# A chunked delta-rule recurrence: triangular inverses in 32x32 array tiles, the solve in 64x64 tiles, transitions with 64 stationary columns

### What is the reference?

```python
def wkv7_scan(S0, r, decay, kk, b, k, v, reverse, emit):
    xs = tuple(jnp.moveaxis(t, 1, 0) for t in (r, decay, kk, b, k, v))

    def step(S, inp):
        r_t, w_t, kk_t, b_t, k_t, v_t = inp
        sa = jnp.einsum('bhvk,bhk->bhv', S, -kk_t)
        S = S * w_t[:, :, None, :] + sa[..., None] * b_t[:, :, None, :] + v_t[..., None] * k_t[:, :, None, :]
        y = jnp.einsum('bhvk,bhk->bhv', S, r_t) if emit else None
        return S, y

    S, ys = lax.scan(step, S0, xs, reverse=reverse)
    return S, (jnp.moveaxis(ys, 0, 1) if emit else None)
...
    for d, rev in enumerate((False, True)):
        dec_c, b_c, k_c = dirs_c[d]
        S_ctx, yc_d = wkv7_scan(S0, r_c, dec_c, kk_c, b_c, k_c, v_c, rev, update_ctx)
        dec_l, b_l, k_l = dirs_l[d]
        _, y_d = wkv7_scan(S_ctx, r_l, dec_l, kk_l, b_l, k_l, v_l, rev, True)
        y_lat.append(y_d)
```

### Which lines change?

The block-diagonal 128x128 products become products of array tiles. The corner of each 64x64 half comes from two rounds of 32x32 tiles, four positions in turn. The solve is done as a half, the coupling, and the other half, in 64x64 tiles with the two directions in turn. The transitions use 64 stationary columns, and the zero half of the values goes. `Xt` gets two buffers, the mask `corner` and its constant go, the transposes of the row of `x` move from the end of a step to ahead of the second half, and the value products are spread between the rounds. The loads follow new semaphores.

```diff
-                for g, (d, e) in enumerate(groups):
-                    b = bank_d(DG * s + g)
                     for q in range(PAIRS):
-                        u = unit(d, e, q)
-                        mm = pe.matmul(C.psum[:, b, q * CH:(q + 1) * CH], prods[:, u, 0, 0:CH], Xn[:, u, :],
-                                       start=True, stop=True)
-                    mm.then_inc(dg, 1)
...
-                        mm = pe.matmul(C.psum[:, b, q * CH:(q + 1) * CH], Wt[:, u, :], Xt[:, u, :], start=True,
-                                       stop=True)
...
-                        mm = pe.matmul(C.psum[:, b, q * CH:(q + 1) * CH], Wt[:, u, :], W[:, u, :], start=True,
-                                       stop=True)
...
-                        mm = pe.matmul(C.psum[i, b, q * CH:(q + 1) * CH], prods[j, u, 0, i], W[j, u, :], start=True,
-                                       stop=True)
...
-                        mm = pe.matmul(C.psum[i, b, q * CH:(q + 1) * CH], Wt[i, u, i], Cs[i, 4 * e + q, :],
-                                       start=True, stop=True)
...
-                        o = C.psum[:, 6 + n % 2, x * (CH + HD) + z:(x + 1) * (CH + HD)]
-                        pe.matmul(o, W[:, u, :], prods[:, u, 0, CH + z:WA], start=True, stop=False)
-                        mm = pe.matmul(o, Vz[:, PAIRS * d + q, e * CH:(e + 1) * CH], prods[:, u, 1, CH + z:WA],
-                                       start=False, stop=True)
...
+    def near(d, b):
+
+        return 2 * b + d
+
+    def far(d, b):
+
+        return 2 * b + 1 - d
+
+    corners = [(0, 0), (1, 1), (0, 1), (1, 0)]
...
+                values(0)
+                pe.wait_ge(kept, NU * (s + 1))
+                pe.wait_ge(xn_ready, NX * (s + 1))
+                for e in range(2):
                     for q in range(PAIRS):
+                        for d, b in corners:
+                            u, n, f = unit(d, e, q), near(d, b), far(d, b)
+                            mm = pe.matmul(of_corner(C.psum[strip(f), corner_bank[n], :])[:, 4 * e + q, :],
+                                           prods[strip(n), u, 0, strip(f)], Xn[strip(n), u, strip(n)], start=True,
+                                           stop=True)
+                mm.then_inc(corner, 1)
+                values(1)
+                values(2)
+                pe.wait_ge(xt_ready[s % 2], NX * (s // 2 + 1))
+                pe.wait_ge(corner_out, 4 * (s + 1))
...
+                            mm = pe.matmul(of_corner(C.psum[strip(n), inverse_bank[f], :])[:, 4 * e + q, :],
+                                           Wc[strip(f), 4 * e + q, :], Xs[strip(f), u, strip(f)], start=True, stop=True)
+                mm.then_inc(inverse, 1)
+                values(3)
+
+                def eight_products(g, lhsT, rhs, out):
+                    for e in range(2):
+                        for x in range(2):
+                            for d in range(2):
+                                u = unit(d, e, 2 * g + x)
+                                o = C.psum[out(d), solve_bank(g, d), (2 * e + x) * CH:(2 * e + x + 1) * CH]
+                                mm = pe.matmul(o, lhsT(d, u), rhs(d, u), start=True, stop=True)
+                    return mm
+
+                pe.wait_ge(ag_free, ag_of(s, 12))
+                for g in range(2):
+                    pe.wait_ge(inverse_out, 4 * s + (2 if g == 0 else 4))
+                    eight_products(g, lambda d, u: Xs[half(d), u, half(d)], lambda d, u: W[half(d), u, :],
+                                   half).then_inc(first, 1)
+                for g in range(2):
+                    pe.wait_ge(first_act, 2 * s + g + 1)
+                    pe.wait_ge(first_dve, 2 * s + g + 1)
+                    eight_products(g, lambda d, u: prods[half(d), u, 0, half(1 - d)], lambda d, u: W[half(d), u, :],
+                                   lambda d: half(1 - d)).then_inc(coupled, 1)
...
+                for g in range(2):
+                    pe.wait_ge(inverse_out, 4 * (s + 1))
+                    pe.wait_ge(coupled_out, 4 * s + 2 * g + 2)
+                    eight_products(g, lambda d, u: Xs[half(1 - d), u, half(1 - d)], lambda d, u: W[half(1 - d), u, :],
+                                   lambda d: half(1 - d)).then_inc(second, 1)
...
+                        def solution(e, h, stop):
+                            return pe.matmul(outs[e][half(h), :], W[:, us[e], half(h)], prods[:, us[e], 0, CH + z:WA],
+                                             start=True, stop=stop)
+
+                        def values_of(e):
+                            return pe.matmul(outs[e][half(1 - e), :], vs[e], prods[:, us[e], 1, CH + z:WA], start=False,
+                                             stop=True)
+
+                        solution(0, 0, True)
+                        solution(0, 1, False)
+                        solution(1, 0, False)
+                        mm = values_of(0)
...
+                        values_of(1)
+                        mm = solution(1, 1, True)
...
+                dve.wait_ge(corner, s + 1)
+                for d, b in corners:
+                    n, f = near(d, b), far(d, b)
+                    nc.vector.tensor_copy(Wc[strip(f), :, :], of_corner(C.psum[strip(f), corner_bank[n], :]))\
+                        .then_inc(corner_out, 1)
+                dve.wait_ge(inverse, s + 1)
+                for d, b in corners:
+                    n, f = near(d, b), far(d, b)
+                    nc.vector.tensor_scalar(Xt[strip(n), s % 2, 8 * d:8 * d + 8, strip(f)],
+                                            of_corner(C.psum[strip(n), inverse_bank[f], :]), -1.0, None, ALU.mult)\
+                        .then_inc(inverse_out, 1)
```

More of the change, by code:

```diff
@@ L140, in shape_constants @@
     return {"k_mats": c, "k_axial": axial, "k_band": band, "k_keep": keep.astype(np.int32),
-            "k_corner": corner, "k_starts": starts}
+            "k_starts": starts}
 PARAM_ROWS = {}
@@ L1837, in recurrence @@
     W = tile(NU, CH)
-    Xn, Xt = tile(NU, CH), tile(NU, CH)
-    Wt = tile(NU, CH)
+    Xn, Xt = tile(NU, CH), tile(2, NU, CH)
+    Wc = tile(2 * PAIRS, BK)
     AR = tile(2, 2 * PAIRS, WA)
@@ L1842, in recurrence @@
     vals = tile(2, PAIRS, CH)
-    Vz = tile(2 * PAIRS, 2 * CH)
+    V = tile(2 * PAIRS, CH)
     x_row = tile(1, D)[:, 0, :]
@@ L1856, in recurrence @@
     columns += [C.slot(1, 1, P, at=at[0] + x * P)[:, 0, :] for x in range(2)]
[L1857 to L1860, removed]
+    names = ("consts", "zeroed", "eyes", "turned", "cleared", "prod", "kept", "ag", "ag_free", "sg", "sg_free", "eg",
+             "e_val", "e_key", "s_new", "yp", "y_out", "v_ready", "xn_ready", "row_ready", "folded", "column",
+             "corner", "corner_out", "inverse", "inverse_out", "first", "first_act", "first_dve", "coupled",
+             "coupled_out", "second", "second_act", "second_dve")
+    (consts, zeroed, eyes, turned, cleared, prod, kept, ag, ag_free, sg, sg_free, eg,
+     e_val, e_key, s_new, yp, y_out, v_ready, xn_ready, row_ready, folded, column,
+     corner, corner_out, inverse, inverse_out, first, first_act, first_dve, coupled,
+     coupled_out, second, second_act, second_dve) = (C.sem(n) for n in names)
     ada_ready = C.ada_ready
@@ L1897, in half, with strip, of_corner, solve_bank @@
         return slice(64 * e, 64 * e + 64)
+    def strip(n):
+        return slice(BK * n, BK * n + BK)
+    def near(d, b):
[3 more added lines that the diff above has]
+    corners = [(0, 0), (1, 1), (0, 1), (1, 0)]
+    corner_bank = {near(d, b): (0, 1, 4, 5)[n] for n, (d, b) in enumerate(corners)}
+    inverse_bank = {far(d, b): (0, 1, 4, 5)[n] for n, (d, b) in enumerate(corners)}
+    def of_corner(x):
+        return x[:, 0:2 * PAIRS * BK].rearrange("p (u c) -> p u c", c=BK)
+    def solve_bank(g, d):
+        return (0, 4)[g] + d
+    def eight(X, r, d, g):
+        return X[r, 8 * d:8 * d + 8, :].rearrange("p (e q) n -> p e q n", e=2)[:, :, 2 * g:2 * g + 2, :]
+    def solved(r, g, d):
+        return C.psum[r, solve_bank(g, d), :].rearrange("p (e q n) -> p e q n", e=2, q=2)
+    def e_bank(p, e):
+        return (6, 0)[p % 2] + e
+    pairs = [(0, 0), (0, 1), (1, 0), (1, 1)]
     def state(s, d, e):
@@ L1904, in _ @@
         def _(pool):
-            for z in (Vz, SI, Xn, Xt):
+            for z in (SI, Xn, Xt[:, 0], Xt[:, 1]):
                 nc.gpsimd.memset(z, 0.0).then_inc(zeroed, 1)
@@ L1915, in _ @@
             tt = nc.gpsimd.tensor_tensor
-            pool.wait_ge(x_ready, 512)
+            pool.wait_ge(xt_ready[0], NX)
             load(0)
@@ L1948, in values, with inverses @@
                     sp.dma_start(vals[:, d, :, :], v_chunked[cs[d], :, :, :]).then_inc(v_ready, 16)
-            def inverses(s, cs):
+            def inverses(s, cs, X, of, ready):
                 for k in range(CH // BK):
-                    r = slice(BK * k, BK * (k + 1))
                     for d in range(2):
[L1954 to L1958, removed]
```

(198 more changed lines are left out.)

37 lines of the change are left out of this document (8 added, 29 removed).

### Where does the old version spend its time?

How to read it: one execution, slowest core, us unless ns; L and a number is a source line. 1 busy time by engine, 2 the same in 40 slices (tenths; PEclk the granted TensorE clock), 3 DMA queues, 4 the chain that set the end, 5 groups by cost and what they waited for, 6 DMA issues and landing times. The chain is left out here.

```text
span 3578.9 us, 45809 instructions
## 1 busy us (share of the span) xinstructions
PE 3274.2 (91%) x17652; PEld 2587.5 (72%) x17652; DVE 1949.7 (54%) x2824; ACT 1156.5 (32%) x2265; POOL 1561.2 (44%) x1195
## 2 busy tenths in 40 slices
PE   5888999999699999889999999999897999899796
PEld 2666787788598888667788878887674566676465
DVE  3278854545444455587733373338413887665736
ACT  4144432333333333332211021102223664144713
POOL 1114645455143441156666666666551001554332
PEclk9988869999899999899999999999996999999887
DMA  4335536232253442343333333334434321222112
GB/s 166 89 106 165 154 118 185 86 83 83 69 140 98 122 125 65 105 144 94 89 94 100 95 89 100 94 100 104 141 101 119 79 60 50 83 81 59 47 52 72
DMA packets 524317, 358.55 MB, mean 100 GB/s; under 512 B 92497, under 2 KB 477382, under 8 KB 524102
## 3 DMA queue, kind: packets, MB, share of 16 engines
q1 hardware_dynamic: 513446, 325.22, 31.6%
q0 software_dynamic: 4608, 16.78, 1.5%
q10 hardware_dynamic: 6048, 13.63, 1.1%
HBM read 276.85 MB, written 78.18 MB: 99 GB/s over the span
## 5 line engine op out<-in xcount | busy, mean ns | idle before, releaser
L2403 PE MATMUL psum<-place,place 128*128 128x512 f32 x2126 | 862.7, 406 | 80.5 <-POOL place L2381 33.5
L2404 PE MATMUL psum<-place,place 128*128 128x512 f32 x2126 | 843.1, 397 | 0.0
L2405 PE MATMUL psum<-place,place 128*128 128x512 f32 x2126 | 841.0, 396 | 0.0
L2379 POOL CAST place<-place 128x1024 fp32r<-128x1024 f32 (+3 forms) x302 | 304.7, 1009 | 1119.9 <-PE psum L2405 674.8
L2381 POOL TENSOR_TENSOR place<-place,place 128x1024 fp32r<-128x1024 f32 (+3 forms) x302 | 691.3, 2289 | 24.2
L2403 PEld LDWEIGHTS psum<-place,place 128*128 128x128 f32 x2126 | 408.7, 192 | 197.9 <-POOL place L2381 51.8
L2404 PEld LDWEIGHTS psum<-place,place 128*128 128x128 f32 x2126 | 408.9, 192 | 90.3 <-issue 7.5
L2405 PEld LDWEIGHTS psum<-place,place 128*128 128x128 f32 x2126 | 408.3, 192 | 87.6
L659 PE MATMUL psum<-place,place 128*128 128x512 f32 (+1 forms) x712 | 289.0, 406 | 22.1 <-issue 10.5
L660 PE MATMUL psum<-place,place 128*128 128x512 f32 (+1 forms) x712 | 273.7, 384 | 0.0
L661 PE MATMUL psum<-place,place 128*128 128x512 f32 (+1 forms) x712 | 273.5, 384 | 0.0
(11 more groups left out here) (325 smaller groups left out, 5592.1 us busy)
## 6 DMA issues: line engine op xcount, KB each, us to landing
place<-in_w_mlp_up SPq DMA_DIRECT2D x64, 512.0 KB, 4.0
place<-in_w_mlp_down SPq DMA_DIRECT2D x64, 512.0 KB, 3.9
place<-in_w_out SPq DMA_DIRECT2D x48, 512.0 KB, 4.0
chunked<-place SPq DMA_DIRECT2D x64, 320.0 KB, 3.6
place<-in_w_in SPq DMA_DIRECT2D x34, 512.0 KB, 5.8
solve<-in_w_ada POOLq DMA_DIRECT2D x32, 512.0 KB, 6.2
place<-in_lru_w_in SPq DMA_DIRECT2D x32, 512.0 KB, 3.8
place<-in_mla_w_in SPq DMA_DIRECT2D x30, 512.0 KB, 4.2
```

The lines of the kernel that those rows point to most:

```text
L2379: nc.gpsimd.tensor_copy(hi, raw).then_inc(self.w_split, 1)
L2403: pe.matmul(ps, self.w_hi[:, j, k, :], hi, start=(k == 0), stop=False)
L2404: pe.matmul(ps, self.w_hi[:, j, k, :], lo, start=False, stop=False)
L2405: mm = pe.matmul(ps, self.w_lo[:, j, k, :], hi, start=False, stop=(k == kt - 1))
```

### How long did it take before?

| what | value |
| --- | --- |
| time, median of 3 runs | 3577.27 us (3573.75 to 3585.76) |
| the profiled execution's own span | 3578.9 us |
| TensorE busy (products) | 3274.2 us, 91% |
| TensorE loading weights (overlaps) | 2587.5 us, 72% |
| VectorE busy | 1949.7 us, 54% |
| ScalarE busy | 1156.5 us, 32% |
| GpSimd busy | 1561.2 us, 44% |

### What did the forecast say?

The prediction took TensorE to bound the recurrence. Solve 5.3, transitions 7.8, 32x32 records 7.2 and waits 3.5 to 4 made about 24.1 us against 27.9, saving 38 us over ten steps: 3541 us, range 3505 to 3585.

### What happened to the run time?

New time over old: 0.9697, so faster.

The changed kernel takes 3468.04 us (median of 4 runs, 3454.23 to 3473.37) against 3576.05 us before (median of 4 runs, 3573.75 to 3585.76). The ratio is 0.9697, with a 95% interval from 0.9654 to 0.974: 108 us, or 3.0%, faster.

A forecast was written before the change was run, and what follows sets the result against it.

The forecast's parts named there:

- TensorE bounds the recurrence: In a recurrence step TensorE is busy 49.75 of 50.00 us; what leaves its queue leaves the end, unless a wait replaces it.
- The cost before: Per recurrence step before the change: five groups of 32 records, 17.5 us, plus 64 transition records, 10.4; sum 27.9 us.
- The solve at 0.055 us a record: After the change, three groups of 64x64 tiles alternating quadrants: 32 x 0.055 = 1.8 us each, 5.3 us together.
- The transitions at half of 96 x 0.163: Transitions become 96 records of 64 stationary columns on alternating, overlapping column halves: 7.8 us a step.
- The 256 records of 32x32 tiles: Records of 32x32 tiles, estimated at a quarter of 0.11, 0.028 us each: 7.2 us a step.
- New waits of 3.5 to 4 us a step: Idle time from narrow-strip evictions, 512 elements at 0.685 us each, four after the corners and four after the inverses.
- The way to a slower kernel: 32x32 records start no closer than 0.055 us, cost 14.1 us; kernel takes 3608 us; slower by over 0.3% given 0.14.
- the predicted saving of 3.8 us: Each of the recurrence's ten steps falls from 27.9 to about 24.1 us in the counted parts, 38 us in all.

### Why was the prediction right in direction and wrong in size?

The main cause of the faster time is that array tiles at different places work at once when the products take them in turn. In the trace each product is two records, and the records of one tile follow 0.109 us apart in the 64x64 products of the solve, 0.163 in the transitions, and 0.032 in the 32x32 products of the corners. At these distances the three parts of a step would take 96 x 0.109 + 96 x 0.163 + 128 x 0.032 = 30.2 us, an estimate from single records; before the change they took 28.9. So smaller tiles one after another would have saved nothing. In turn, a record of another tile starts about 0.007 us behind, between two of the first, and the three parts took 15.3 us.

The order was also changed by itself. With the same products in the same small shapes, but ordered in runs of one tile, the kernel took 3561.38 us; in turn it takes 3468.04 us; before the change it took 3576.05 us. So 93 of the 108 us were gone with the order; by ratios to the kernel before on the same chip, 0.995 against 0.9697, it is 2.5 of 3.0 per cent. This is not a clean measure of the overlap, for two reasons. In the recurrence, where 89 us of it lie, some 62 us are the longer rounds at full clock, and some 42, by subtraction, came with a lower clock of TensorE: the mean granted clock of the stage was 0.88 in runs, 0.96 in turn and 0.99 before the change. Some 15 us less idle time hides a part of both. And tiles still overlap where one run ends and the next begins, so the runs do not show what no overlap at all would cost.

The steps of the prediction:

- TensorE bounds the recurrence, the stage of ten steps that the change acts on, so what leaves its queue leaves the end: right. A step fell from 51.67 to 39.23 us with TensorE busy for 38.20 of them, and the stage's 105.9 us came through to the end.
- The cost before, 27.9 us a step for inverse, solve and transitions: nearly right. It was 28.87 us.
- The solve at 0.055 us a record, 5.3 us a step: a little low. It took 6.09 us, 0.06 to 0.07 us a record.
- The transitions at half of 96 x 0.163, 7.8 us: right, 7.85 us. That column halves overlap was read from a later product of the kernel before, and with the products of one column half in runs of 12 records the transitions took 10.85 us.
- The 256 records of 32x32 tiles at 0.028 us each, 7.2 us: wrong, and the main miss. The two rounds took 1.39 us together. The count was twice too large: a round has one product for each of 16 units and each of the unit's two corners, so it is 32 products and 64 records, 128 in both rounds. And 0.028 us is about what a record costs in a run of one tile (0.029 us was measured with the rounds in runs). With four tiles in turn it costs 0.69 / 64 = 0.011 us. The prediction halved the price for two tiles in the solve and the transitions, but did not divide it for four tiles here. The Trainium skill, page "TensorEngine Tiling (Array Packing)", section "Key Properties", says that tiles operate independently and that different ones can load weights and multiply in parallel. The trace agrees, at 0.011 against 0.029 us.
- New waits of 3.5 to 4 us a step for evictions: wrong. TensorE's idle time in an undisturbed step is 1.03 us. The corner strips were taken for 512 elements at 0.685 us each; they have 256, at 0.420 us. The four behind the first round take 1.7 us and hide behind two groups of value products. Behind the second round TensorE waits 0.47 us, and what ends that wait is ScalarE's eviction of the last value products, not the strips.
- The way to a slower kernel, 32x32 records that start no closer than 0.055 us: it did not come about. Even in runs of one tile they came 0.029 us apart.

The sum closes for an undisturbed step. To the predicted saving of 3.8 us, the small rounds add 7.2 - 1.39 = 5.8, the waits 3.75 - 1.03 = 2.7, and the cost before 28.87 - 27.9 = 1.0; the solve takes back 0.8 and the transitions 0.05. That is 12.45 us, and 51.67 - 39.23 is 12.44. So close a match is in part luck, as the 0.25 us that TensorE was idle in a step before are left out.

Ten such steps would be 124 us, and the stage gained 105.9: some 18 us were given back. Waits of TensorE from 1000 to 1335 us in the changed kernel (us in total, times, longest) hold 11.6 of it, under a releaser that the profile only calls "issue", time in which the engine waited for nothing that it shows. L2068 are the value products, L2092 the second corner round, L2103 the solve, L2121 transposes:

```profile
PE psum L2068 <- issue: 3.8, 1, 3.8
PE psum L2092 <- issue: 3.7, 1, 3.7
PE psum L2103 <- issue: 3.1, 2, 2.6
PE psum L2121 <- issue: 1.0, 1, 1.0
```

The kernel before has no such idle time in that stage. The rest, some 6 us, fits the lower mean clock, 0.96 against 0.99. Around the 3.7 us, by windows (span, busy time of TensorE, its weight loads, VectorE, ScalarE and GpSimd, then granted clock, DMA share and GB/s):

```profile
1251.88:1254.50 2.62, 2.58 (x81) 2.47 (x75) 1.68 (x4) 0.77 (x2) 2.46 (x3) 1.00 0.99 285
1254.70:1258.30 3.60, 0.00 (x0) 0.00 (x0) 0.00 (x0) 0.00 (x0) 2.85 (x3) 0.94 1.07 316
1258.33:1264.90 6.57, 6.09 (x58) 5.84 (x59) 2.52 (x6) 1.12 (x3) 2.28 (x3) 0.51 0.61 116
1264.90:1290.00 25.10, 24.87 (x294) 20.58 (x289) 17.47 (x29) 9.87 (x21) 6.68 (x7) 1.00 0.32 84
```

TensorE stands still for 3.6 us while the DMA engines are full (1.07), and the 6.57 us behind it run at clock 0.51. What it waits for was not tested, but the trace points to its instructions. In each of the three longest waits one 16 KB packet of a DMA queue that the profile calls "instruction" is moved, and TensorE goes on 1.4 to 1.5 us after its end: packets to 1050.34, 1215.23 and 1256.90 us, the next products at 1051.83, 1216.68 and 1258.33. Why these packets came late is open. Full DMA engines alone do not explain it, as their share was 1.27 and 1.04 in corner rounds that ran without a wait.

### What carries over to other kernels?

Small products gain most from an array tile of their own when the next product in program order belongs to another tile, so write the loop over tile positions innermost. As a lower bound, price a record as its price in one tile over the number of tiles in turn: here that gives 0.055, 0.082 and 0.008 us for the solve, the transitions and the corners, and 0.061 to 0.069, 0.082 and 0.011 were measured. Count the products of a new loop nest from its ranges, and take the eviction's elements from the access pattern, before any of them goes into a sum. Where the order is wrong, the loss can be larger than the stretch itself, since the clock behind it may fall: with the products of the corner rounds in runs of one tile, the rounds at full clock account for some 23 us in ten steps, and the recurrence took 43 us more.

### What did the runs show of the hardware that was not expected?

Records of 32x32 tiles with 32 moving columns started 0.011 us apart on average with four tiles in turn, and 0.029 us apart in runs of one tile. The Trainium skill, page "TensorE: Matmul & The Clock Gate", section "Wait — 56ns, not 53.3ns?", says that starts never come closer than about 25 ns, however few columns. That agrees with the runs of one tile (29 ns) and not with four in turn (11 ns), where the measurement decides.

A fully busy TensorE lost its clock: with the corner rounds in runs it was busy for 1.83 of 1.83 us in the first round at clock 1.00, and the granted clock fell to 0.50 (1.2 GHz) before the second. In the step shown of the changed kernel the rounds in turn, 0.68 us each, left it at 1.00. There were stretches at 0.50 in the changed kernel too, most of them during or just after a time in which TensorE stood still; its mean over the stage was 0.96, against 0.86 with the corner rounds in runs.

Runs of one tile overlapped with the next run: with the transitions in runs of 12 records a step's transitions took 10.85 us, between 7.85 in turn and the 15.6 us of no overlap, and with the solve in runs of eight a record took 0.077 us, not the 0.109 of records of one tile.
